# Attention probabilities turned by a DMA transpose instead of TensorE, with the values stationary

**Profiler page.** One profiled execution on the slowest core, in us unless ns is written; L12 is line 12 of the kernel. 1 busy time (PEld: TensorE's weight loads), 2 busy tenths in 40 slices (PEclk: granted clock), 3 DMA queues, 4 the chain that ended last, 5 costly groups with the idle time before them and its releaser, 6 DMA issues.

```text
span 949.9 us, 17251 instructions; the slowest of 8 cores (941.0 to 949.9 us)
## 1 busy us (share of the span) xinstructions
PE 883.8 (93%) x5833; PEld 481.7 (51%) x5928; DVE 614.0 (65%) x1154; ACT 463.8 (49%) x818; POOL 71.2 (7%) x137
## 2 busy tenths in 40 slices
PE   5779999999999898999999999999999997999993
PEld 2234655454544443444556766666666654444441
DVE  1025778878889722656705488888889897155656
ACT  0056466966867711122255459485767865021221
POOL 9000001000000040000020000000000000000000
PEclk9999999999999898999999999999999999999997
DMA  9998067644344179997585222323233222974323
GB/s 122 162 185 146 12 102 104 97 67 61 53 67 67 27 134 222 243 225 232 169 159 100 43 37 49 68 46 65 49 50 63 46 46 45 190 268 175 149 85 111
DMA packets 27070, 103.07 MB, mean 109 GB/s; under 512 B 4188, under 2 KB 7388, under 8 KB 20648
## 3 DMA queue, kind: packets, MB, share of 16 engines
q0 software_dynamic: 19920, 60.33, 40.7%
q1 hardware_dynamic: 7064, 41.62, 12.5%
HBM read 144.53 MB, written 18.14 MB: 171 GB/s over the span
## 4 chain that ended last, share of the span: by engine, by line
PE 73%; DMA 8%; DVE 8%; issue 5%; ACT 2%; POOL 2%; DVEq 0%; another core or an unknown queue 0%; ACTq 0%; POOLq 0%; SPq 0%
PE p_PS L523 39%; PE p_PS L689 22%; DMA s_wb<-win 5%; PE p_PS L642 3%; PE p_PS L536 3%; DMA s_woA<-wouta 3%; PE p_PS L668 2%; PE p_PS L617 2%; DVE s_yy L1156 1%; POOL s_w L1203 1%; PE p_PS L580 1%; POOL s_xT L1200 1%; DVE s_PTs L1057 1%; PE p_PS L681 1%; DMA yp<-s_yy 1%
## 5 line engine op out<-in xcount | busy, mean ns | idle before, releaser
L523 PE MATMUL p_PS<-s_xT,s_wb 128*128 128x512 bf16 (+2 forms) x2464 | 456.2, 339 | 9.8 <-issue 4.0
L523 PEld LDWEIGHTS p_PS<-s_xT,s_wb 128*128 128x128 bf16 x2528 | 239.8, 98 | 194.0 <-issue 9.5
L888 ACT ACTIVATE p_PS<-s_yy,s_lnst 128x2048 f32<-128x2048 f32 (+1 forms) x17 | 33.5, 1972 | 217.1 <-DVE s_lnst L1181 217.1
L689 PE MATMUL p_PS<-s_woA,s_uT 128*128 128x512 bf16 (+1 forms) x534 | 128.6, 386 | 4.5 <-DMA s_woA<-wouta 3.9
L689 PE MATMUL p_PS<-s_woB,s_uT 128*128 128x512 bf16 (+1 forms) x533 | 126.5, 382 | 4.4 <-ACT p_PS L888 2.6
L1173 DVE SCALAR_TENSOR_TENSOR s_yy<-s_yy,p_PS 128x512 f32<-128x512 f32 (+1 forms) x68 | 44.7, 683 | 114.9 <-PE p_PS L689 88.4
L857 ACT ACTIVATE s_P<-s_ssc,s_negm 128x193 bf16<-128x193 f32 (+3 forms) x272 | 99.9, 443 | 26.1 <-DVE s_osb L1045 25.6
L689 PEld LDWEIGHTS p_PS<-s_woA,s_uT 128*128 128x128 bf16 (+1 forms) x544 | 54.1, 100 | 70.5 <-issue 8.8
L689 PEld LDWEIGHTS p_PS<-s_woB,s_uT 128*128 128x128 bf16 (+1 forms) x544 | 53.8, 99 | 69.1 <-issue 7.1
L1196 POOL DMA_DIRECT2D s_wb<-win x62 | 33.1, 543 | 652.5 <-PE p_PS L523 641.7
L798 ACT ACTIVATE s_tA<-p_PS,s_bth 128x512 f32<-128x512 f32 (+2 forms) x80 | 48.7, 609 | 47.2 <-PE p_PS L523 33.7
(11 more groups left out here) (133 smaller groups left out, 859.5 us busy)
## 6 DMA issues: line engine op xcount, KB each, us to landing
s_wb<-win POOLq DMA_DIRECT2D x62, 512.0 KB, 6.1
s_yy<-xp SPq DMA_DIRECT2D x16, 1024.0 KB, 12.1
yp<-s_yy SPq DMA_DIRECT2D x15, 1024.0 KB, 4.5
s_woA<-wouta POOLq DMA_DIRECT2D x8, 1024.0 KB, 16.2
s_xT<-xt POOLq DMA_DIRECT2D x16, 272.0 KB, 69.8
s_xT<-xt POOLq DMA_DIRECT2D x16, 256.0 KB, 18.9
s_woB<-woutb POOLq DMA_DIRECT2D x4, 1024.0 KB, 15.0
s_w<-w POOLq DMA_DIRECT2D x16, 128.0 KB, 17.2
```

The costliest lines, as they stand in the source:

```text
L523: ins = e.matmul(PS[:, b, 0:hi - lo], lhsT=wpart(p, i, k), rhs=xT[:, k, lo:hi], start=(k == 0), stop=(k == 15))
L689: ins = e.matmul(PS[0:nr, b, :], lhsT=uT[:, k, t * 128:t * 128 + nr], rhs=rhs, start=(k == 8), stop=(k == 7))
```

**Timings so far.**

| what | before |
|---|---|
| median of three times | 949.7 us |
| span of the profiled execution (slowest core) | 949.9 us |
| TensorE busy | 883.8 us (93%) |
| VectorE busy | 614.0 us (65%) |
| ScalarE busy | 463.8 us (49%) |
| chain of work that ended last, TensorE's share | 73% |
| DMA's share of that chain | 8% |

**Task.**

```python
z = x @ W_in + b_in
q, k, v, g_attn, x_lru, g_lru = split(z)
# A: banded attention, 16 query heads on 4 key/value heads, head size 64,
#    chunks of 64 queries against at most 192 keys, one learned sink per head
s = einsum('bnqhgd,bnkhd->bnhgqk', q, k) * 64 ** -0.5 - slopes * dist     # masked outside the band
m = max(max(s), sink)
e = exp(s - m)
p = e / (sum(e) + exp(sink - m))
oA = einsum('bnhgqk,bnkhd->bnqhgd', p, v)
# B: causal convolution of width 4, then a gated linear recurrence (LRU) over time
oB = rglru(conv(x_lru))
u = concat(oA * silu(g_attn), oB * silu(g_lru))
y = layer_norm(alpha * x + u @ W_out)
```

**Modification.** The exponentials go to a tile `Pe`, and ScalarE adds up each row, with the sink's column in it, while it computes them. VectorE inverts the sums and scales the probabilities into a padded tile `P` of 256 columns for each of the 4 tiles (step N, in place of T). The SP queue then issues one DMA transpose of 128 x 1,024 bf16 into `PTs`. In step V the values are the stationary operand and `PTs` is the moving one, so the output comes out with the head's dimension on the partitions, and O reads it from PSUM without a turn. The values step alternates between banks 6 and 7, and bank 5 joins the ring of the projection groups (four banks, not three). The table HALVES is changed, and the buffer that the software queue keeps for its descriptors is 8,192 bytes, set by hand.

```diff
+RING = (0, 1, 2, 5)
...
-l - - lll - - l ll lll lll - - - - l - - ll - - ll ll - l l l - SE S S Tl VE l TSlE VElTS - l OTVl EOS lTVOE OlSV -
+l - - lll - - l ll lll lll - - - - l - - ll - - ll ll - l l l - SE S S Nl E l VNSlE ElNS - Vl Nl ES OVlNE OlS OV OVNES
...
--- - - - l l - l - - - l - - l - - - l - - ll - - l l - ll lll - l - - - l l ll - l l - ll - - S E S S TEl TlV El OlSV
-TSlEOVE TSlVOlET OSlVTS El VTOSE l V ETSO l VSlTO - - - lE - OlVETSll TVEOS - VlETSO lVOTSEl - TVlSOE VSl - OlET - l
+- - - - l l - l - - - l - - l - - - l - - ll - - l l - ll lll - l - - - l l ll - l l - ll - - S E S S NEl Nl El VlS
+NSlEE OVNSllEN OVSlNS OVEl OVNSE l OV ENS Vl OSlN - OV - lE - lENSll NES OV OVlENS lNSEl OV OVNlSE Sl OV VlEN - Ol
...
-    nc = bass.Bass("TRN2", target_bir_lowering=False)
+    nc = bass.Bass("TRN2", target_bir_lowering=False, dynamic_dma_scratch_size=8192)
...
-    P = sb("P", [128, 2, 4, 194], BF16)
+    Pe = sb("Pe", [128, 2, 4, 194], BF16)
+    P = sb("P", [128, 2, 4, 256], BF16)
...
         def values(p, n):
             j, i = UNITS[p][n]
             u = PL.unit[(p, n)]
-            ko_, nk = keys_of(p, i)
+            b = 6 + u % 2
...
+            e.wait_ge(tr_in[u % 2].sem, 16 * (u // 2 + 1))
+            bank_wait(b)
...
+                parts = [(0, V[:, (i + 1) // 2 - i % 2, :, :], 128), (1, V[:, i // 2 + 1, :, :], 128)]
+                parts = parts[1:] if p == 0 and i < 2 else parts
+            for q, (half, vt, nk) in enumerate(parts):
+                for h in range(2):
+                    ins = e.matmul(PS[64 * h:64 * h + 64, b, 0:256].rearrange("p (a q) -> p a q", a=2),
+                                   lhsT=vt[0:nk, 2 * j + h, :], rhs=PTs[0:nk, u % 2, 4 * h + half:4 * h + half + 3:2, :],
+                                   start=(q == 0), stop=(q == len(parts) - 1))
...
             for w in range(4):
-                if w == 0:
-                    e.wait_ge(tt_d.sem, 3 * u + 3)
-                    if u >= 2:
-                        e.wait_ge(tp_mm.sem, u - 1)
-                        e.wait_ge(nm_d.sem, 3 * (u - 1))
-                ins = e.activation(out=P[:, u % 2, w, ko_:ko_ + nk + 1], in_=ssc[:, u % 2, w, ko_:ko_ + nk + 1],
-                                   func=AF.Exp, scale=0.125, bias=negm[:, u % 2, w:w + 1])
+                ins = e.activation(out=Pe[:, u % 2, w, 0:nk + 1], in_=ssc[:, u % 2, w, ko_:ko_ + nk + 1], func=AF.Exp,
+                                   scale=0.125, bias=negm[:, u % 2, w:w + 1], accum_out=den[:, u % 2, w:w + 1])
...
+            e.wait_ge(ex_a.sem, u + 1)
+            rc_d.on(e.reciprocal(out=rinv[:, u % 2, :], in_=den[:, u % 2, :]))
...
+            for w in range(4):
+                ins = e.tensor_scalar(out=P[:, u % 2, w, at:at + nk], in0=Pe[:, u % 2, w, 0:nk],
+                                      scalar1=rinv[:, u % 2, w:w + 1], scalar2=None, op0=ALU.mult)
+            nm_d.on(ins)
...
+            e.wait_ge(nm_d.sem, u + 1)
+            if u >= 2:
+                e.wait_ge(pv_mm.sem, u - 1)
+            tr_in[u % 2].on(e.dma_start_transpose(out=PTs[:, u % 2, :, :], in_=P[:, u % 2, :, :].rearrange("p w k -> p (w k)")), 16)
```

More of the change, by code:

```diff
@@ L37 @@
 KOUT = 4
+RING = (0, 1, 2, 5)
 STAGES = (0, 1, 2, 3, 5, 6, 7, 8, 9, 11, 12, 13)
 HALVES = ["""
-l - - lll - - l ll lll lll - - - - l - - ll - - ll ll - l l l - SE S S Tl VE l TSlE VElTS - l OTVl EOS lTVOE OlSV -
-TES - VSllTEl l O V lTESO - TOVElS - Vll TSOEl - VlOTSlE VlS - ETlS - OlTV l E - lOlVSET lO VlO El lOTS lTVSE -
-llVTSOE - l OVTS - OVESllll - - T l l - l VE TOSl E lVOTSE - lVETOS - TSV lll - OElllV - - l E OlTlS - l - OVlTS E
-lVSOlTE - ll SVlOT - l E llVESlO l - - - - lTS VlTOlVOElElTS TVOlll - EO - VT - OVl - O
+l - - lll - - l ll lll lll - - - - l - - ll - - ll ll - l l l - SE S S Nl E l VNSlE ElNS - Vl Nl ES OVlNE OlS OV OVNES
+- SllNEl l V - OlNES V ONElS - OVll NSEl V OlNSlE lS OV VENlS - lN l OVE - llSEN l OVl OEl OVlNS lNSE O VllNSE - OVl
+NS - OVESllll - OV N l l - l E NSl VE OlNSE - OVlENS - OVNS lll V Elll - OV l E lNlS - Ol - lNS E OVlSlNE - OVll SlN -
+OVl E llESl l OV - - - lNS lNlElElNS Nlll OVOV OVE - ON - Vl - OVO
 """.split(), """
-- - - - l l - l - - - l - - l - - - l - - ll - - l l - ll lll - l - - - l l ll - l l - ll - - S E S S TEl TlV El OlSV
-TSlEOVE TSlVOlET OSlVTS El VTOSE l V ETSO l VSlTO - - - lE - OlVETSll TVEOS - VlETSO lVOTSEl - TVlSOE VSl - OlET - l
-OVTlES - - - lTlV l OVES TlES - lOVETSl OVTES OVTSE - OVTEl lOS l OTS Vl ll - El - TSV l - - OVlE - TlSEO lTVSOlElVE l
-lTS TSlOllV - - l - ll - - El - O TlVOSl VESl ETlOS l TVlOEl - V llT lE l - OlSV - TlSE OVlTlSE O VlT lOEll V - - OT -
-OVlO
+- - - - l l - l - - - l - - l - - - l - - ll - - l l - ll lll - l - - - l l ll - l l - ll - - S E S S NEl Nl El VlS
+NSlEE OVNSllEN OVSlNS OVEl OVNSE l OV ENS Vl OSlN - OV - lE - lENSll NES OV OVlENS lNSEl OV OVNlSE Sl OV VlEN - Ol
+NlES - OV - lNl l VES NlES OV lENSl NES OVNSE OV OVNEl lS OVl ONS l Oll V El - NS l V - lE - OVNlSE lNSlElE Ol OVVlNS
+NSlll - OV l - ll - - El - - NlSl OESl OVENlS Vl ONlEl - OV llN VlE l - lS - OVNlSE lNlSE - OVlN OlEll V O V N - OVOOl
 """.split()]
@@ L82, in steps_in @@
     out, lru = [], []
-    count = dict.fromkeys("SETVO", 0)
+    count = dict.fromkeys("SENVO", 0)
     halves = iter(HALVES[p])
@@ L139, in take @@
             nonlocal ring
-            if ring % 3 == openb:
+            if RING[ring % 4] == openb:
                 ring += 1
             ring += 1
-            return (ring - 1) % 3
+            return RING[(ring - 1) % 4]
         for p in range(2):
@@ L262, in check @@
                 assert at[("S", n)] > at[("ev", "K%d" % j, last)] and at[("S", n)] > at[("v", NTILE[p] - 1)]
-                assert at[("S", n)] < at[("E", n)] < at[("T", n)] < at[("V", n)] < at[("O", n)]
+                assert at[("S", n)] < at[("E", n)] < at[("N", n)] < at[("V", n)] < at[("O", n)]
                 if n >= 2:
-                    assert at[("V", n - 2)] < at[("E", n)] and at[("O", n - 2)] < at[("V", n)]
+                    assert at[("N", n - 2)] < at[("E", n)] and at[("O", n - 2)] < at[("V", n)]
+                if n >= 4:
+                    assert at[("V", n - 4)] < at[("N", n)]
 PL = Plan()
@@ L305, in build @@
     cvs = dout("cvs", [2, 3, 1024]); hs = dout("hs", [2, 1024])
-    place = {"at": 16512}
+    place = {"at": 8320}
     def sb(name, shape, dt, at=None):
@@ L328, in build @@
     KTs = sb("KTs", [128, 2, 2, 128 + NS], BF16)
-    V = sb("V", [128, 9, 4, 65], BF16)
-    Vn = sb("Vn", [NS, 2, 4, 65], BF16)
-    Vc = sb("Vc", [128, 2, 4, 65], BF16)
+    V = sb("V", [128, 9, 4, 64], BF16)
+    Vn = sb("Vn", [NS, 2, 4, 64], BF16)
+    Vc = sb("Vc", [128, 2, 4, 64], BF16)
     identb = sb("identb", [128, 128], BF16)
@@ L351, in build @@
     rinv = sb("rinv", [128, 2, 4], F32)
-    osb = sb("osb", [128, 2, 256], BF16)
     lnst = sb("lnst", [128, 4, 8], F32)
@@ L382, in build @@
     ssc = sb("ssc", [128, 2, 4, 194], F32)
-    P = sb("P", [128, 2, 4, 194], BF16)
+    Pe = sb("Pe", [128, 2, 4, 194], BF16)
+    P = sb("P", [128, 2, 4, 256], BF16)
     PTs_at = place["at"]
-    PTs = sb("PTs", [128, 2, 1024], BF16)
+    PTs = sb("PTs", [128, 2, 8, 128], BF16)
     assert place["at"] <= 229344
@@ L448, in build @@
     ex_a = Sig(nc, "scores_exp")
[L449 to L453, removed]
+    rc_d = Sig(nc, "sums_inverted")
+    nm_d = Sig(nc, "probs_scaled")
+    pz_d = Sig(nc, "probs_padded")
+    tr_in = [Sig(nc, "probs_turned_%d" % i) for i in range(2)]
     pv_mm = Sig(nc, "values_summed")
@@ L457, in build @@
     hist_d = Sig(nc, "history_kept")
-    pt_set = Sig(nc, "turn_banks_cleared")
     y_mm = Sig(nc, "outproj_group")
@@ L596, in scores @@
             ko_, nk = keys_of(p, i)
-            if n == 0:
-                e.wait_ge(pt_set.sem, p + 1)
             if i == 0:
@@ L620, in scores @@
             free[3] = free[4] = (tt_d, 3 * u + 1)
-        def turn(p, n):
-            j, i = UNITS[p][n]
-            u = PL.unit[(p, n)]
-            ko_, nk = keys_of(p, i)
[L626 to L645, removed]
         def values(p, n):
@@ L654, in values @@
                     e.wait_ge(cv_in.sem, 32)
-            e.wait_ge(pc_d.sem, u + 1)
-            bank_wait(7)
+            e.wait_ge(tr_in[u % 2].sem, 16 * (u // 2 + 1))
+            bank_wait(b)
             if i >= 16:
[L659 to L662, removed]
-            else:
[L664 to L671, removed]
-            pv_mm.on(ins)
[L673 to L683, removed]
+                parts = [(0, Vc[:, i - 16, :, :], 128), (1, Vn[:, i - 16, :, :], NS)]
+            else:
+                parts = [(0, V[:, (i + 1) // 2 - i % 2, :, :], 128), (1, V[:, i // 2 + 1, :, :], 128)]
[5 more added lines that the diff above has]
+                                   start=(q == 0), stop=(q == len(parts) - 1))
+            pv_mm.on(ins)
+            free[b] = oev_sig(p, n)
         def y_part(p, t, cg, rows):
@@ L724, in prog_pe @@
                     scores(p, st[1])
```

(79 more changed lines are left out.)

**Forecast.** TensorE's instruction stream was taken to set the pace; 80 us less on it, with 25 us of that returned in waits on ScalarE and VectorE, gave 895 us, range 865 to 960 us.

**Effect.** Run time went up by 8.5%.

The changed kernel took 1032.5 us (median of four runs), and the kernel before 949 to 950 us in its undisturbed runs: a ratio of 1.085, with a 95% interval of 1.0825 to 1.0879. It is slower by 8.5%. (Each kernel now and then has a run that is disturbed whatever its code, and the ratios leave those out.)

The account below looks back on a forecast made before the run.

Parts of the forecast that it names:

- The work taken off TensorE: On TensorE, turns and old values matmuls of 110 us go, about 30 us of new values matmuls come: net 80 us.
- The transpose hidden behind 9 us: Between steps N and V, the 256 KB transpose, priced by a 3.0 us store, hides in about 9 us.
- The rival that I named: Transposes at 12 us beside weight loads make TensorE stand 136 us, about 1005 us; chance of slower by over 2%: 0.16.
- 25 us returned to ScalarE and VectorE as busy engines: In the attention, TensorE's waits on VectorE and ScalarE, with 51 us of new accumulator reads, return 25 of 80 us.
- VectorE's gain: VectorE loses the 46.5 us copy, gets four scalings instead of the division, and gains little beyond that copy.

**Why the prediction was wrong.**

The forecast was 895 us, from 80 us less work on TensorE and 25 us of it given back. The measured time was 1032 us, against 949 to 950 us for the kernel before. The main cause of the slowdown is that the new path hands each unit's work over twice where TensorE can be made to wait, and it waits: 56.3 us for DMA transposes that land late beside weight loads, and 51.4 us for the PSUM banks of the values step, which VectorE or ScalarE read out late. More of its work also falls at the 1.2 GHz level of its clock, which costs some 27 us more. With both waits taken away (the projection's weight loads beside the attention cut to an eighth, the output weights there to almost nothing, and three output banks in place of two) the kernel took 952.7 us, 80 us less and level with the kernel before; each of the two alone gave about 34 to 38 us.

- **The work taken off TensorE.** I took 110 us off (busy and idle time) and put 30 us back, net 80. The busy time of a group of four matmuls holds the tail of its last one, under which the next group already runs: 48.9 us of turns were 44.7 us from start to start, 19.2 us of output turns only 10.8, and the values matmuls came to 25 us. The net is 61 us of work and the 10 us of idle time, 71 us. Mis-sized by 9 us, and not what turned the result.
- **The transpose hidden behind 9 us.** This is the step that failed first. I took the 3.0 us landing of one 256 KB store as the price of every transpose, and 9 us as the room for each. The price held for the transposes that had no load beside them (3.1 us in the median, at most 5.4). The Trainium skill, page "Advanced Engine Details and Errata", section "X-Bar Transpose (TRN2)", says: "TRN2 transpose DMAs are as fast as regular DMAs". The trace agrees with that for a transpose alone. But 49 of the 68 ran beside weight loads, and the longest took 23.2 us. The room was 8.0 us in the median, and under 5 us in 12 units. With the loads made light the longest took 5.7 us and TensorE's waits for them fell from 56.3 to 7.5 us. The trace had offered the warning: in the kernel before, the DMA engines were already 0.62 busy from 143 to 200 us, in the first attention stretch.
- **The rival that I named.** It had every transpose at 12 us and 1005 us in all. The direction was right and the shape wrong: the median was 3.4 us, and 14 waits, the longest 12.6 us, made the loss. A median or a mean of landings would not have shown it.
- **25 us returned to ScalarE and VectorE as busy engines.** This step failed in its cause. I had ScalarE at some 82 of 87 us in the middle of the attention (the window's own 60 exponentials with reads of 186 ns make it 80) and VectorE close behind TensorE. A wait came, 51 us of it, but neither engine was near full: in such a window ScalarE was busy 64.7 and VectorE 66.9 of 100 us. The 272 accumulator reads took 53.1 us by themselves, near the 51 forecast, but they overlap the exponentials: with the row sums left out ScalarE was busy only 24 us less, so this term was more than twice too large. The kernel then took 1018.1 us, only some 12 to 14 us less, with the bank waits still at 48 us. With a third output bank they fell to 9.9 us and the kernel took 994.1 us. What counted was where the read-out of the output bank stands in VectorE's list (in the longest wait, behind 8 us of other work), and how many units of slack the banks give. That the old path's turns on TensorE gave the other engines the time they needed is my reading, and no run tested it.
- **VectorE's gain.** I had it gain a little more than the copy of 46.5 us. It gained 21 us (614.0 to 593.2). The copy and the old division with its sums and reciprocals had taken 98 us (46.5, 28.9, 10.5 and 12.1), the scalings take 54.5 us (265 ns each) and the reciprocals 11.7.
- **The clock, which I left out.** The mean granted clock fell from 0.984 to 0.942. In the windows of the first pass it was 0.87, 0.72 and 0.82 around stands of up to 12.6 us, where most of the attention before ran at 1.00. The Trainium skill, page "TensorE: Matmul & The Clock Gate", section "HAM oscillation — how this bites in real kernels", tells of a kernel whose waits for DMA throttle TensorE time and again, at half of the throttled time as the price. The trace agrees: 71 us of work at 1.2 GHz against 17 before, (71 - 17) / 2 = 27 us. The two kinds of wait share in it: with the light loads alone it was 64 us, with three output banks alone 59 us, and with both 24 us.

What stays open: with both waits gone the kernel is level with the one before, though TensorE has 61 us less to do. 45 us of that are idle time that the kernel before did not have (83 against 38 us), up to 7 us of it an effect of the experiment, in which VectorE had a constant to set. At most 6 us more, an estimate, are the 93 ns that a 512-column matmul in front of a values group takes beyond its 216 ns. The rest is not accounted for. Whether another order of the steps could win the rest was not tried. Nor is it shown how the DMA engines share their time between the small packets of a transpose (21 ns) and the large ones of a load (599 ns), only that the loads make the transposes late.

**What to carry to other kernels.**

When work moves from a busy engine to DMA, do not price the DMA by its landing alone: find out what else is in flight at those moments, and take the worst landing, since the engine that waits stands for the late ones and not for the median. A hand-off also needs slack in buffers: one more PSUM bank was worth 38 us here, and that is net of the bank that the projection ring gave up for it, in front of whose groups TensorE stood at most 11 us more. And count busy time of short matmul groups from start to start, and allow for the half-speed time that waits bring. The busy time of a small instruction that overlaps the next one is no price either: the accumulator reads were 53 us busy and cost ScalarE 24 us.

**What the runs showed of the hardware.**

- A DMA transpose of 128 x 1,024 bf16 from SBUF to SBUF made 1,056 packets (1,024 of 256 B and 32 of 4 B), and landed 3.1 us after its issue when alone. Beside loads that cast f32 to bf16 the longest took 16.5 to 25.9 us, by core, while the median packet still took 18 ns.
- The issue of a transpose holds the SP queue for at least 1.23 us, and for up to 8.3 us while earlier ones are under way; a plain transfer held it for 0.35 us in the median and 1.7 us at most.
- Values matmuls of 256 columns with 64 output rows each took 87 ns from start to start in the mean at the 2.4 GHz level, against 110 ns for value projection matmuls of 256 columns with 128 output rows. The two that fill the two halves of the output rows started 4 ns apart (median). A 512-column projection matmul in front of such a group, or in front of the scores, took 309 ns to the next start, and 216 ns elsewhere.
- A ScalarE accumulator read took 195 ns, 53.1 us for 272 of them, but overlapped the next exponential: from one exponential's start to the next 439 ns with it, 346 ns without, and 24 us of ScalarE's busy time in all.
